# Rotary products of the latent maxima in four groups of 32 rows, with the PSUM banks dealt out anew

## The diff under test

The rotary product of a latent maximum is taken over 32 rows in place of 96. The 32 rotary key rows are spread by DMA over four groups of 32 partitions, one group for each 512 keys (`kr_rows`), and the rotary queries are copied to all four groups (`qr_rows`). Three chunks are issued as one burst: three rotary products from three groups, then three latent products. `x_ps` gets three banks; `o_ps` becomes the two halves of one bank, so that a head's first weighing waits until the previous head's output has been copied out; ScalarE copies it ahead of the exponentials it used to follow.

```diff
-        x_ps, o_ps = keep["psum"][:, 4:6, :], keep["psum"][:, 6:8, :]
+        X_SLOTS = 3
+        x_ps, o_ps = keep["psum"][:, 4:7, :], keep["psum"][:, 7, :].rearrange("p (a c) -> p a c", a=2)
+
+        GROUPS_OF_ROWS = P // ROPE
+        kr_rows, qr_rows = sb("kr_rows", [P, HALF], F32R), sb("qr_rows", [P, HEADS, OWN], F32R)
+        kr_spread, qr_spread = sem("kr_spread"), sem("qr_spread")
...
         def absorbed(g):
-            src = o_ps[:, :, :] if g == 0 else s_ps[:, 1, :, :]
-            return src.rearrange("p b (m c) -> p b m c", m=2)
+            return s_ps[:, g, :, :].rearrange("p b (m c) -> p b m c", m=2)
...
+                def spread_queries(half):
+                    sp.wait_ge(qr_high, half + 1)
+                    heads = cols(half, GROUP)
+                    for k in range(GROUPS_OF_ROWS):
+                        sp.dma_start(qr_rows[cols(k, ROPE), heads, :].bitcast(F32), qr[0:ROPE, heads, :].bitcast(F32)
+                                     ).then_inc(qr_spread, 16)
...
                 for h in range(2):
                     load_values(h)
+                for k in range(GROUPS_OF_ROWS):
+                    sp.dma_start(kr_rows[cols(k, ROPE), :].bitcast(F32), krs[0:ROPE, cols(k, HALF)].bitcast(F32)
+                                 ).then_inc(kr_spread, 16)
+                spread_queries(0)
...
                     load_values(h)
+                    if h == 2:
+                        spread_queries(1)
...
                 for i in range(NU):
                     h, u = divmod(i, UNITS)
+                    if u == 0 and h > 0:
+                        copy_output(h - 1)
                     if i + 2 < NU:
                         exponentials(i + 2)
                     if i == LATER:
                         turn_queries(1)
                         rotary_high(1)
-                    if u == 0 and h > 0:
-                        copy_output(h - 1)
                     if u == UNITS - 1 and h + 2 < HEADS:
                         repeat_keys(h + 2)
...
+                def latent_maxima(h, first, i):
+                    if h % GROUP == 0 and first == 0:
+                        pe.wait_ge(abs_high, 2)
+                        pe.wait_ge(kr_spread, 16 * GROUPS_OF_ROWS)
+                        pe.wait_ge(qr_spread, 16 * GROUPS_OF_ROWS * (h // GROUP + 1))
+                    pe.wait_ge(x_read, i)
+                    chunks = [(x_ps[:, (i + n) % X_SLOTS, :], *MAX_CHUNKS[first + n]) for n in range(3)]
+                    for out, t, c, _ in chunks:
+                        rows = cols(c, ROPE)
+                        nc.tensor.matmul(out, qr_rows[rows, h, cols(t, P)], kr_rows[rows, :], start=True, stop=False)
+                    for out, t, c, _ in chunks:
+                        nc.tensor.matmul(out, qabs_hi[:, h, cols(t, P)], lat_hi[:, cols(c, HALF)], start=False, stop=True
+                                         ).then_inc(x_scored, 1)
...
-                    if i >= 2:
-                        pe.wait_ge(x_read, i - 1)
-                    out = x_ps[:, i % 2, :]
+                    if kind == "lat_max":
+                        if k % 3 == 0:
+                            latent_maxima(h, k, i)
+                        return
+                    if i >= X_SLOTS:
+                        pe.wait_ge(x_read, i - X_SLOTS + 1)
+                    out = x_ps[:, i % X_SLOTS, :]
...
-                        nc.tensor.matmul(out, qabs_hi[:, h, cols(t, P)], lat_hi[:, cols(c, HALF)], start=True, stop=False)
-                        last = nc.tensor.matmul(out, qr[0:3 * ROPE, h, cols(t, P)], krs[0:3 * ROPE, cols(c, HALF)],
-                                                start=False, stop=True)
...
-                    elif i == 1:
-                        pe.wait_ge(abs_ready, 2)
+                    else:
+                        pe.wait_ge(abs_ready, i + 1)
...
-                                pe.wait_ge(abs_ready, 2)
                                 pe.wait_ge(ones_set, 1)
-                            if h >= 2:
-                                pe.wait_ge(o_read, h - 1)
+                            else:
+                                pe.wait_ge(o_read, h)
```

More of the change, by code:

```diff
@@ L982, in copy_output @@
                     rows = h % 2 * HD
-                    nc.scalar.activation(o_raw[rows:rows + HD, h // 2, :], o_ps[0:HD, h % 2, 0:OWN], ACT.Copy)
+                    nc.scalar.activation(o_raw[rows:rows + HD, h // 2, :], o_ps[0:HD, h % 2, :], ACT.Copy)
                     for k in range(HD // ONES):
                         last = nc.scalar.activation(sums[rows + k * ONES:rows + (k + 1) * ONES, h // 2, :],
-                                                    o_ps[HD:HD + ONES, h % 2, 0:OWN], ACT.Copy)
+                                                    o_ps[HD:HD + ONES, h % 2, :], ACT.Copy)
                     last.then_inc(o_read, 1)
@@ L1063, in read @@
                     dve.wait_ge(x_scored, INDEX[x] + 1)
-                    src = x_ps[:, INDEX[x] % 2, :]
+                    src = x_ps[:, INDEX[x] % X_SLOTS, :]
                     if kind in ("max", "lat_max"):
```

## The computation

```
h = rmsnorm(x);  p = h @ w_in                       # split into fq, fk, fv, f_logit, q_lat, kv_lat, k_rope_raw
# group A (forgetting attention), head width 64
logits = fq.fk / 8 + (cum_log_f[q] - cum_log_f[k]), masked to k <= q
# group B (latent attention), 64 plain columns and 32 rotary ones
q_mla = [cq_nope, rope(cq_rope)];  k_mla = [k_nope, rope(k_rope_raw)]   # the rotary key is shared by all heads
logits = q_mla.k_mla / sqrt(96), masked to k // 64 <= q // 64
o = [softmax @ fv, softmax @ v_mla] @ w_o;  x = x + o
x = x + relu(rmsnorm(x) @ w_ff1)**2 @ w_ff2;  out = rmsnorm(x)
```

## Baseline

| what | value |
|---|---|
| median of 3 runs (lowest, highest) | 714.16 us (712.4, 731.87) |
| profiled execution, its time and its span (slowest core, core 3) | 711.63 us, 709.8 us |
| spans of the 8 cores | 704.8 to 709.8 us |
| first and last rotary product of the latent maxima (48 in all) | 309.8 and 412.2 us |
| busy from 320 to 330 us: TensorE, VectorE, ScalarE | 10.00, 6.90, 5.79 of 10 us |
| granted clock, 290 to 300, 300 to 310, 310 to 410 us | 0.50, 0.59, 1.00 of full |
| waits of the group A maxima's product (L1144) for VectorE, 268 to 420 us | 1.6 us (7 times) and 0.3 us (once) |
| first boundary: head 1's first weighing starts | 319.69 us |
| first boundary: ScalarE's copy of head 2's keys | 320.99 us, for 1.91 us |

### One profiled run, no edit

The page is one execution under the profiler, slowest core; times in us unless marked ns, Lnnn a source line. Parts: engine busy times, 40 slices in busy tenths (PEclk is TensorE's granted clock), DMA queues, the critical chain, the costliest instruction groups (busy, mean ns, idle before and its releaser), DMA issues. The chain is left out here.

```text
span 709.8 us, 10960 instructions; the slowest of 8 cores (704.8 to 709.8 us)
## 1 busy us (share of the span) xinstructions
PE 669.2 (94%) x4254; PEld 582.0 (82%) x4254; DVE 500.4 (70%) x843; ACT 323.6 (46%) x502; POOL 96.2 (14%) x72
## 2 busy tenths in 40 slices
PE   4998899999999998599999999999999999999995
PEld 4986889989899897488888876766888999888994
DVE  4668989999897788566667658767756655555554
ACT  5565233743743544446333433523455544455443
POOL 2224112322322135030000000100000000000001
PEclk9999999999999999689999999999999999999998
DMA  7883423325423303935454130001837666666521
GB/s 184 240 234 111 102 64 90 94 76 139 94 72 96 136 16 107 186 71 120 110 132 91 31 122 28 0 1 35 279 131 225 219 181 191 193 185 196 186 89 60
DMA packets 69291, 87.25 MB, mean 123 GB/s; under 512 B 37268, under 2 KB 55524, under 8 KB 68068
## 3 DMA queue, kind: packets, MB, share of 16 engines
q1 hardware_dynamic: 69240, 86.55, 43.9%
HBM read 72.77 MB, written 13.79 MB: 122 GB/s over the span
## 5 line engine op out<-in xcount | busy, mean ns | idle before, releaser
L669 PE MATMUL psum<-k_work_hi,p_w_hi 128*128 128x256 f32 (+1 forms) x408 | 117.7, 288 | 1.0 <-DVE p_w_lo L466 1.0
L669 PE MATMUL psum<-k_work_hi,p_w_lo 128*128 128x256 f32 (+1 forms) x408 | 114.5, 281 | 0.0
L669 PE MATMUL psum<-k_work_lo,p_w_hi 128*128 128x256 f32 (+1 forms) x408 | 114.5, 281 | 0.0
L1647 DVE TENSOR_TENSOR c_w_lo<-k_w_raw,c_w_hi 128x1024 fp32r<-128x1024 f32 x48 | 58.6, 1222 | 32.3 <-ACT c_w_hi L1567 32.1
L669 PEld LDWEIGHTS psum<-k_work_hi,p_w_hi 128*128 128x128 f32 (+1 forms) x408 | 74.0, 181 | 3.4 <-DVE p_w_lo L466 2.7
L669 PEld LDWEIGHTS psum<-k_work_lo,p_w_hi 128*128 128x128 f32 (+1 forms) x408 | 74.1, 182 | 0.6
L669 PEld LDWEIGHTS psum<-k_work_hi,p_w_lo 128*128 128x128 f32 (+1 forms) x408 | 74.1, 182 | 0.0
L1075 DVE CUSTOM_DVE_ANT_0 f_scratch<-psum,f_max_masks 128x512 f32<-128x512 f32 x64 | 43.5, 692 | 20.1 <-PE psum L1153 9.7
L669 PE MATMUL psum<-p_w_hi,k_work_hi 128*128 128x512 f32 x128 | 51.5, 403 | 0.5 <-DVE p_var L484 0.5
L1567 ACT ACTIVATE c_w_hi<-k_w_raw 128x1024 fp32r<-128x1024 f32 x48 | 49.2, 1048 | 4.9 <-PEq L1293 3.1
L669 PE MATMUL psum<-p_w_hi,k_work_lo 128*128 128x512 f32 x128 | 51.1, 399 | 0.0
(11 more groups left out here) (260 smaller groups left out, 1862.1 us busy)
## 6 DMA issues: line engine op xcount, KB each, us to landing
k_w_raw<-w_ff SPq DMA_DIRECT2D x64, 512.0 KB, 4.4
k_work_raw<-x_t SPq DMA_DIRECT2D x32, 256.0 KB, 4.6
feat<-p_w_raw SPq DMA_DIRECT2D x32, 256.0 KB, 3.1
p_w_raw<-w_kv SPq DMA_DIRECT2D x8, 612.0 KB, 6.1
f_ka<-feat SPq DMA_DIRECT2D x8, 512.0 KB
f_kb<-feat SPq DMA_DIRECT2D x8, 512.0 KB, 6.7
f_v<-v_dram SPq DMA_DIRECT2D x8, 512.0 KB, 5.3
k_w_raw<-w_o SPq DMA_DIRECT2D x8, 512.0 KB, 8.5
```

Source lines behind the costliest of these rows:

```text
L669: op = nc.tensor.matmul(out, w[i], a[j], start=start and k == 0, stop=stop and k == 2, skip_group_check=shared)
L1647: nc.vector.tensor_tensor(w_lo[i % RING], raw[:, i % RAW, :], w_hi[i % RING].bitcast(F32), ALU.subtract).then_inc(w_ready, 1)
```

## Expected

TensorE was taken to bound the kernel; savings of 11.4 us (bursts, third bank) against 10 us of output-copy waits and 6.5 us of burst waits gave +5 us: 719 us, range 709 to 727.

## Measured

Run time went up by 2.5%.

The changed kernel took 734.03 us (median of 4 runs, 729.54 to 736.41) against 717.48 us for the kernel before (4 runs): a ratio of 1.0247, 95% interval 1.0142 to 1.0353. Forecast were 719 us, in a range of 709 to 727. The profiled execution took 729.54 us.

The account below looks back on a forecast made before the run.

Parts of the forecast that it names:

- the wait for the one output bank: At a head's first weighing, waiting for the previous output's copy: 4.4 us once, 1.1 at five boundaries, 0.3 last; 10 us.
- the slow end of the range: 32-row products serial (16 x 0.3 us) and 0.59 clock back after the 4.4 us hole (5 us): 729 us; chance 0.10.
- the third bank: In the latent maxima: a third bank removes 1.9 us of their waits.
- The saving of the bursts: In TensorE's latent chunks: 1.2 us per burst against about 1.8 for three chunks, 0.6 saved in 16 bursts, 9.5 us.
- 6.5 us of waits for VectorE: Before bursts, which need all three banks read: 3.5 us at first bursts plus 3 us at second ones.
- The second wait of a burst: At a head's second burst, behind three readings of 0.7 us ending some 0.4 us late: 3 us in eight heads.
- a head's first burst, behind the cast of a row: The first burst follows the row product and waits for its cast: 0.5 us in seven heads, 3.5 us.

## Review

### Why the prediction failed

**The main cause: the wait for the one output bank.** With both halves of one bank as outputs, a head's first weighing must wait until ScalarE has copied the previous head's output, and ScalarE came to that copy late, behind the repeated keys and, once, the rotary split. TensorE stood idle for 11.4 us in seven holes, and its clock fell to half at 33 of the 48 holes of over 1 us that the eight cores had. Put alone into the kernel before, with none of the bursts, this wait made it slower by 2.7% (ratio 1.0266), the whole change by 2.5% (1.0247). With the key copy and the split moved behind the output copy the holes fell to 1.7 us, and the time to that of the kernel before (1.0008).

**The step that failed: the clock.** The prediction had this wait, its place and about its size: 4.4 us at the first boundary, 1.1 at five, 0.3 at the last, 10 us together, against 4.6, 1.2 to 1.4 and 0.2, 11.4 us together. But it put each hole into the sum as its own length, with TensorE at full clock behind it, and kept the clock for the slow end of the range, with a loss of 5 us and a chance of one in ten. The trace of before had shown what can stand behind idle time here: TensorE came out of a wait of 5.8 us into a stretch granted 0.50. These are the first product behind that wait, and the stretch from 290 to 300 us (busy TensorE, weight loads, VectorE, ScalarE, GpSimd, then the granted clock), on core 3:

```profile
288.93 1.19 PE L1144 MATMUL psum<-f_ka,f_qa 67*128 67x512 f32 x2 [5.83 <-DMA f_qa<-fixed]
```

```profile
290.00:300.00 10.00, 7.51 (x30) 5.14 (x30) 7.50 (x16) 2.56 (x4) 0.00 (x0) 0.50 0.94 160
```

In the changed kernel the granted clock was 0.50 (1.2 GHz) for 12.6 us behind the first hole on the slowest core, and for 3.3 us behind some of the short holes; the mean core lost 9.0 us more to it than before (17.8 against 8.8, as busy time times the share of the clock that was not granted). With products put into the holes, so that the copy and the weighing were as late as ever but TensorE was not idle, the clock stayed up, and 7.9 of the attention stage's 15.9 extra microseconds came back (from the first scores to the last weighing 127.5 against 135.4 us; 119.5 before). So about half of the loss is the lower clock, about half what the holes cost over what the change saves. The parts add up: 11.4 of holes, 9.0 of clock and 1.8 that the bursts cost, less some 6 for the third bank (both below), make 16.2. The Trainium skill says under "TensorE: Matmul & The Clock Gate", Part 1, that the throttled state is the default and activity releases it; the kernel with filled holes agrees, with 1.00 in place of 0.50 behind the first one.

**The saving of the bursts: right in the burst, wrong in the sum.** Forecast was a saving of 0.6 us in each of 16 bursts, 9.5 us, with 6.5 us of waits for VectorE set against it, a net gain of 3. Measured was a net loss of some 1.8. The burst itself came out as forecast (1.22 us against a forecast of 1.2), and the 32-row products did overlap: three in 0.43 us, where one 96-row product took 0.24. The Trainium skill has this overlap under "TensorE: Matmul & The Clock Gate", "Why this matters for your kernels", with 3.07 times for four such products; three here gave 1.7 times (3 x 0.24 against 0.43). But as chunks of one bank each, a latent and a rotary product had shared their step with the weighings between them: three weighings took 0.18 + 0.17 + 0.16 = 0.51 us between the chunks, and 0.72 us one after another behind a first burst. And a first burst waits for the cast of the row before it: from the weighing ahead of it to its first product 0.92 us passed (348.63 to 349.55), in a head that also turns a pair of latent rows; in such a head the chunk came after 0.46 us before, and after 0.18 with three banks and the products as before. Up to the next scores, a head's second burst took 2.57 us from the mask ahead of it, where three single chunks took 2.74; its first took 2.70 us from the weighing ahead in place of 2.45, and 3.20 in place of 2.65 in a head with latent rows (each with three banks and the holes nearly gone). What remained was a loss: with the holes nearly gone, two heads took 28.61 us with the bursts and 28.16 us with the products as before. The Trainium skill's "TensorEngine Tiling (Array Packing)", "PSUM Bottleneck", says that tiling speeds TensorE up and not the emptying of PSUM; here first bursts waited for VectorE's cast out of a bank five times on the slowest core, 1.9 us in all by the list of waits.

**The third bank: much under-sized.** Its worth was taken from the waits that the profile lists, 1.9 us. But the listed wait counts from the modelled end of the product before, as here on core 3 of the kernel before:

```profile
317.64 0.30 PE L1219 MATMUL psum<-f_e_more,f_v 128*96 128x64 f32 x2
318.15 0.50 PE L1144 MATMUL psum<-f_ka,f_qa 67*128 67x512 f32 x1 [0.21 <-DVE f_part_max L1070]
```

The wait is listed with 0.21 us, but 0.51 us pass from start to start, and 0.11 at the same place with three banks. With three banks, the products as before and the key copy behind the output copy, two heads took 28.16 us in place of 29.19 although each still had a hole of 0.23 us. That gives an estimate of (1.03 + 2 x 0.23) / 2 = 0.75 us a head, 6 us over eight. This error and that of the bursts went in opposite directions and nearly cancelled.

**The second wait of a burst did not come.** Of the 6.5 us of waits, 3.5 were forecast for a head's first burst, behind the cast of a row, and the list shows 1.9 to 2.5 us of them by the core. The other 3 us, for a head's second burst behind VectorE's reading of the first, are in no list of waits: from the mask of the scores to the second burst 0.20 us passed (312.84 to 313.04), where 0.11 had passed to the chunk, 0.1 us a head.

**What stays open.** With the bursts the mean core lost 17.8 us to the clock, with the products as before 15.0 at the same holes, in one profiled execution each; whether that is chance or the place of the holes was not tried. The 6 us of the third bank stay an estimate, since no kernel had it without the wait.

### What to carry to other kernels

When a buffer is given up, ask which engine empties it and what that engine does just before, and move that work behind the emptying: here this was worth 2.4% and cost no instruction. Price a hole in a stretch where TensorE has been busy by its length and by the lower clock that the trace shows behind other idle time, not by its length alone. A saving in a product counts only from neighbour to neighbour: packing products into a burst takes them away from the short ones that they had covered, and the whole burst needs its banks free at once.

### What the chip showed that was not expected

Short holes suffice, but not always. Behind holes of 1.2 to 1.4 us the granted clock was 0.50 for some 3.3 us on several cores, and on one core (6) it stayed at 1.00 behind every hole but the first, in the same execution of the same instructions. In the kernel before with only the new wait put in it fell behind a hole of 0.95 us on core 1, and on four cores behind one of 0.82 us, there for 10 us. Behind holes of 0.24 us, in the kernel with the key copy moved and the products as before, it did not fall on any core. In the kernel with only the wait put in, cores of one execution differ in the stage by steps: about 132.6, 138 and 144 us, with a granted clock of 0.92, 0.88 to 0.89 and 0.84 to 0.85 over it.
